# A two-layer hybrid attention step: first attention in two key passes, layer-1 modulation later, units reordered

### What is the reference?

```python
def _layer(x, mod, norm_g, w_in, q_g, k_g, conv_w, conv_b, pool_w, pool_scale, w_out, angs, ctx_k, ctx_v):
    shift, scl, gate = jnp.split(mod, 3, axis=-1)
    xn = _rmsnorm(x, norm_g) * (1 + scl) + shift
    proj = xn @ w_in
    q, k, v, z_a, h_c, b_c, c_c, z_c, u_p, z_p = jnp.split(proj, SPLIT_IDX, axis=-1)
    ...
    attn = _attend(q, k_all, v_all) * jax.nn.silu(z_a)
    conv = b_c * _short_conv(c_c * h_c, conv_w, conv_b) * jax.nn.silu(z_c)
    pool = _pool_mix(u_p, pool_w, pool_scale) * jax.nn.silu(z_p)
    out = jnp.concatenate([attn, conv, pool], axis=-1) @ w_out
    return x + gate * out, k, v

    # reference(): for both layers
    mod = (jax.nn.silu(c) @ w_ada[l] + b_ada[l])[:, None, :]
    ...
y_prompt, y_sample = _rmsnorm(h, final_g), _rmsnorm(z, final_g)
```

### Which lines change?

The first stage makes the keys of two latent groups (3 and 1) instead of four. The first attention takes the keys of those two groups for three heads, then all keys of the fourth head, then the remaining keys of the three heads; partial sums are held in borrowed buffers (`part`, `psums`). The keys of the other two groups are made at the start of that attention, with their normalised rows in a borrowed buffer (`xnq`). The six pieces of layer-1 modulation move to the fourth stage with attention (four of them) and the fifth (two); their weights pass through a buffer of four pieces instead of eight, so that the second half of a piece is loaded only after the first half was multiplied. Of the three stages in PAIRED only the fifth attention stays. Seven of the eight final output products are begun with seven of their eight terms before the last head is ready (OA), and ended with the eighth. In the last group VectorE adds the second half of each row instead of GpSimd. All unit lists are rewritten in another order.

```diff
-K0 = [("K", 0, g) for g in (0, 1, 2, 3)]
+K0 = [("K", 0, g) for g in (3, 1, 0, 2)]
...
-FIRST_KEYS = (12, 13, 14, 15, 8, 9, 10, 11, 0, 1, 2, 3, 16, 17)
-LAST_KEYS = (4, 5, 6, 7)
-PAIRED = (S0[2], S0[3], S1[0])
+FIRST_KEYS = {S0[0]: (12, 13, 14, 15, 4, 5, 6, 7), S1[0]: (12, 13, 14, 15, 8, 9, 10, 11, 0, 1, 2, 3, 16, 17)}
+LAST_KEYS = {S0[0]: (0, 1, 2, 3, 8, 9, 10, 11, 16, 17), S1[0]: (4, 5, 6, 7)}
+PAIRED = (S1[0],)
+FIRST_READY = {S0[0]: K0[1], S1[0]: K1[2]}
 SHORT = [(P0, j, (0, 1)) for j in range(4)], [(P1, j, (0, 1)) for j in range(4)]
 LONG = {t: [(t, j, ALL_KEYS) for j in range(4)] for t in LATENT}
 SEGMENTS = dict(LONG)
 SEGMENTS[S0[1]] = LONG[S0[1]][0:2] + SHORT[0] + LONG[S0[1]][2:4]
-SEGMENTS[S1[0]] = [(S1[0], 0, FIRST_KEYS), (S1[0], 1, FIRST_KEYS), (S1[0], 2, FIRST_KEYS + LAST_KEYS), (S1[0], 3, ALL_KEYS),
-                   (S1[0], 0, LAST_KEYS), (S1[0], 1, LAST_KEYS)]
+SEGMENTS[S0[0]] = ([(S0[0], j, FIRST_KEYS[S0[0]]) for j in (0, 1, 2)] + [(S0[0], 3, FIRST_KEYS[S0[0]] + LAST_KEYS[S0[0]])]
+                   + [(S0[0], j, LAST_KEYS[S0[0]]) for j in (0, 1, 2)])
+SEGMENTS[S1[0]] = [(S1[0], 0, FIRST_KEYS[S1[0]]), (S1[0], 1, FIRST_KEYS[S1[0]]), (S1[0], 2, FIRST_KEYS[S1[0]] + LAST_KEYS[S1[0]]), (S1[0], 3, ALL_KEYS),
+                   (S1[0], 0, LAST_KEYS[S1[0]]), (S1[0], 1, LAST_KEYS[S1[0]])]
...
-MODS = in_groups(mod_units(0, (4, 5))) + in_groups(mod_units(1, range(6)))
-QA, QB, QD = query_units(S0[0], [("KT", K0[3])]), query_units(S0[1]), query_units(S0[2])
+MODS = in_groups(mod_units(0, (4, 5)))
+MODS1 = in_groups(mod_units(1, range(4))), in_groups(mod_units(1, (4, 5)))
+QA, QB, QD = query_units(S0[0], [("KT", K0[1])]), query_units(S0[1]), query_units(S0[2])
...
+    (None, [("WQ", 0), ("MA", 0, 0, 0), ("MA", 0, 0, 1), ("MT", 0, 0), ("MA", 0, 1, 0), ("S", K0[0]), ("MA", 0, 1, 1), ("S", K0[1]), ("MA", 0, 2, 0),
+        ("XE", K0[0]), ("MA", 0, 2, 1), ("MA", 0, 3, 0), ("Y", K0[0]), ("MT", 0, 1), ("MA", 0, 3, 1), ("MT", 0, 2), ("N", K0[0], 0), ("MT", 0, 3),
+        ("N", K0[0], 1), ("Y", K0[1]), ("N", K0[0], 2), ("N", K0[0], 3), ("KV", K0[0], 0), ("KV", K0[0], 1), ("KX", K0[0]), ("RM", K0[0]),
+        ("N", K0[1], 0), ("N", K0[1], 2), ("N", K0[1], 1), ("N", K0[1], 3), ("XE", K0[1]), ("KX", K0[1]), ("KV", K0[1], 0), ("WF", 0),
+        ("KV", K0[1], 1), ("KT", K0[0]), ("RM", K0[1]), ("KC", K0[0]), ("RL", K0[3]), ("KC", K0[1]), ("Q", S0[0], 0), ("KT", K0[1]), ("RM", S0[0]),
+        ("Q", S0[0], 1), ("QC", S0[0], 0), ("Z", S0[0], 0), ("Z", S0[0], 1), ("QC", S0[0], 1), ("Z", S0[0], 2), ("QT", S0[0], 0), ("Q", S0[0], 2),
+        ("QT", S0[0], 1), ("Z", S0[0], 3), ("Q", S0[0], 3), ("QC", S0[0], 2), ("QC", S0[0], 3), ("S", K0[2]), ("QT", S0[0], 2), ("QT", S0[0], 3),
+        ("S", K0[3])]),
+    (S0[0], [("N", K0[2], 0), ("Y", K0[2]), ("RL", S0[1]), ("XE", K0[2]), ("N", K0[2], 1), ("N", K0[2], 2), ("N", K0[2], 3), ("KV", K0[2], 0),
+        ("Y", K0[3]), ("KV", K0[2], 1), ("N", K0[3], 0), ("XE", K0[3]), ("idle", 4), ("N", K0[3], 1), ("RM", K0[2]), ("N", K0[3], 2),
+        ("N", K0[3], 3), ("KC", K0[2]), ("KV", K0[3], 0), ("XH", S0[0]), ("CK", 0), ("H", S0[0]), ("KT", K0[2]), ("RM", K0[3]), ("KV", K0[3], 1),
+        ("KC", K0[3]), ("f", S0[0], "zp1"), ("f", S0[0], "zp0"), ("f", S0[0], "u1"), ("KT", K0[3]), ("by", 26), ("f", S0[0], "u0"),
+        ("f", S0[0], "h0"), ("f", S0[0], "c0"), ("f", S0[0], "h1"), ("f", S0[0], "c1"), ("XH", S0[1]), ("PO", S0[0], 1), ("f", S0[0], "zc0"),
+        ("f", S0[0], "b0"), ("PO", S0[0], 0), ("idle", 4), ("f", S0[0], "zc1"), ("f", S0[0], "b1"), ("idle", 8), ("Y", S0[1]), ("MA", 0, 4, 0),
+        ("H", S0[1]), ("N", S0[1], 0), ("N", S0[1], 1), ("MA", 0, 4, 1), ("N", S0[1], 2), ("N", S0[1], 3), ("Q", S0[1], 0), ("Q", S0[1], 1),
+        ("Z", S0[1], 0), ("RM", S0[1]), ("QC", S0[1], 0), ("QC", S0[1], 1), ("Z", S0[1], 1), ("idle", 2), ("Z", S0[1], 2), ("idle", 12),
+        ("MT", 0, 4), ("QT", S0[1], 0), ("Q", S0[1], 2), ("Z", S0[1], 3), ("QT", S0[1], 1), ("Q", S0[1], 3), ("MA", 0, 5, 0), ("MA", 0, 5, 1),
+        ("MT", 0, 5), ("QC", S0[1], 2), ("f", S0[1], "zp1"), ("f", S0[1], "zp0"), ("QC", S0[1], 3), ("QT", S0[1], 2), ("S", P0), ("f", S0[1], "u1"),
+        ("f", S0[1], "u0"), ("QT", S0[1], 3), ("f", S0[1], "h0"), ("f", S0[1], "c0"), ("f", S0[1], "h1"), ("f", S0[1], "c1"), ("PO", S0[1], 1),
+        ("f", S0[1], "zc0"), ("f", S0[1], "b0"), ("PO", S0[1], 0)]),
...
+        ("QT", S0[3], 1), ("MA", 1, 0, 0), ("Q", S0[3], 3), ("MA", 1, 0, 1), ("f", S0[3], "zp1"), ("QC", S0[3], 2), ("f", S0[3], "zp0"),
+        ("QC", S0[3], 3), ("f", S0[3], "u1"), ("QT", S0[3], 2), ("idle", 8), ("MT", 1, 0), ("MA", 1, 1, 0), ("QT", S0[3], 3), ("f", S0[3], "u0"),
+        ("MA", 1, 1, 1), ("f", S0[3], "h0"), ("f", S0[3], "c0"), ("f", S0[3], "h1"), ("f", S0[3], "c1"), ("PO", S0[3], 1), ("f", S0[3], "zc0"),
+        ("MA", 1, 2, 0), ("f", S0[3], "b0"), ("MA", 1, 2, 1), ("MT", 1, 1), ("PO", S0[3], 0), ("f", S0[3], "zc1"), ("f", S0[3], "b1"), ("idle", 2),
+        ("MA", 1, 3, 0), ("MT", 1, 2), ("S", K1[1]), ("MA", 1, 3, 1), ("MT", 1, 3), ("S", K1[0])]),
...
+        ("QT", S1[0], 0), ("Z", S1[0], 1), ("idle", 8), ("QC", S1[0], 1), ("MA", 1, 4, 0), ("Q", S1[0], 2), ("idle", 8), ("MA", 1, 4, 1),
+        ("QT", S1[0], 1), ("MA", 1, 5, 0), ("QC", S1[0], 2), ("MT", 1, 4), ("Q", S1[0], 3), ("MA", 1, 5, 1), ("QC", S1[0], 3), ("idle", 2),
+        ("MT", 1, 5), ("Z", S1[0], 2), ("QT", S1[0], 2), ("QT", S1[0], 3)]),
...
+        ("PO", S1[1], 1), ("F", P1, 3), ("f", S1[1], "zc0"), ("F", P1, 1), ("f", S1[1], "b0"), ("PO", S1[1], 0), ("f", S1[1], "zc1"),
+        ("f", S1[1], "b1"), ("OA", S1[1], 0, 0), ("OA", S1[1], 0, 1), ("OA", S1[1], 1, 0), ("OA", S1[1], 1, 1)]),
+    (None, [("OA", S1[1], 2, 0), ("OA", S1[1], 2, 1), ("OA", S1[1], 3, 0), ("AT", S1[1], 3), ("O", S1[1], 0, 0), ("O", S1[1], 0, 1),
+        ("O", S1[1], 1, 0), ("O", S1[1], 1, 1), ("O", S1[1], 2, 0), ("O", S1[1], 2, 1), ("O", S1[1], 3, 0), ("O", S1[1], 3, 1), ("F", S1[1], 0),
+        ("F", S1[1], 1), ("F", S1[1], 2), ("F", S1[1], 3)]),
...
+TAIL_BANKS = (0, 1, 5, 4, 4)
...
+        psums = T("psums", [128, 3, 2, 4], F32)
...
+        xnq = qg[:, 2, :, :].rearrange("p g (k n) -> p (g k) n", n=512)
...
-        part = [lastf[:, 3056 + 520 * j:3056 + 520 * (j + 1)].rearrange("p (v i d) -> p v i d", v=2, i=4) for j in range(2)]
+        part = {S0[0]: [kvp[:, 0:1024].bitcast(F32)] + [mixf[:, 2, 2 * h:2 * h + 2, :].rearrange("p a b -> p (a b)").bitcast(F32) for h in range(2)],
+                S1[0]: [lastf[:, 3056 + 512 * j:3056 + 512 * (j + 1)] for j in range(2)]}
         fgb = xb[:, 15, :]
         sth = uph[:, 0:16]
         strips = gbc[:].rearrange("p (s c) -> p s c", s=2)
+        strip1 = kvp[:, 0:1024].bitcast(F32)
         wp = wo[:].rearrange("p k c -> p (k c)").bitcast(F32).rearrange("p (s c) -> p s c", s=8)
+        wp1 = qg[:, 2, :, :].rearrange("p a b -> p (a b)").bitcast(F32).rearrange("p (s c) -> p s c", s=4)
+
+        def piece(l, k):
+            return wp1[:, k % 4, :] if l else wp[:, k, :]
+
+        def strip(l, n):
+            return strip1 if l else strips[:, MOD_ORDER.index((l, n)) % 2, :]
...
+        def acc_by(t, nn):
+
+            return "dve_acc" if t == S1[1] and nn else "pool_acc"
...
+            def out_begun(t, i, nn):
+
+                if (i, nn) == (0, 0):
+                    e.wait_ge(*at("d_wo", t[1]))
+                    for j in range(4):
+                        if j != last_head(t):
+                            e.wait_ge(*at("dve_am", t, j))
+                    e.wait_ge(*at("dve_mix", t, 6))
+                    e.wait_ge(*at("dve_mix", t, 7))
+                    e.wait_ge(*at("pool_mix", t, 1))
+                b = take((t, "o", i, nn), ("dve_om", t, i, nn))
+                for n, k in enumerate([k for k in range(8) if k != last_head(t)]):
+                    first(e.matmul(banks[b], lhsT=(mix(t)[:, k, :] if k < 4 else feats(t, k - 4))[:, i * 128:(i + 1) * 128],
+                                   rhs=wo[:, k, nn * 512:(nn + 1) * 512], start=(n == 0), stop=False, skip_group_check=True))
+                    if n % 2 or n == 6:
+                        yield
+
+            def out_ended(t, i, nn):
+
+                if (i, nn) == (0, 0):
+                    e.wait_ge(*at("dve_am", t, last_head(t)))
+                k = last_head(t)
+                e.matmul(banks[bank_of[(t, "o", i, nn)]], lhsT=mix(t)[:, k, i * 128:(i + 1) * 128], rhs=wo[:, k, nn * 512:(nn + 1) * 512],
+                         start=False, stop=True, skip_group_check=True).then_inc(*up("acc", t, "o", i, nn))
+                yield
+
             def out_unit(t, i, nn):
+                if (t, i, nn) in BEGUN:
+                    yield from out_ended(t, i, nn)
+                    return
...
+                        if kt in FIRST_KEYS.get(t, ()):
+                            wait_once(("act_kt", FIRST_READY[t]))
+                            if kt >= 16:
+                                wait_once(("act_ck", t[1]))
```

(51 more changed lines are left out.)

118 lines of the change are left out of this document (78 added, 40 removed).

### Where does the old version spend its time?

The page is one execution under the profiler, slowest core; times in us unless marked ns, Lnnn a source line. Parts: engine busy times, 40 slices in busy tenths (PEclk is TensorE's granted clock), DMA queues, the critical chain, the costliest instruction groups (busy, mean ns, idle before and its releaser), DMA issues.

```text
span 1178.7 us, 20877 instructions; the slowest of 8 cores (1159.1 to 1178.7 us)
## 1 busy us (share of the span) xinstructions
PE 901.1 (76%) x7932; PEld 435.8 (37%) x7932; DVE 525.1 (45%) x943; ACT 628.9 (53%) x792; POOL 357.3 (30%) x411
## 2 busy tenths in 40 slices
PE   1555469897979979987887875667767768997985
PEld 0244224443344444433443443333433335433332
DVE  0056335342644646653554433432325264665353
ACT  0164135663655546556677857545754535645651
POOL 2035231121314314602441532332221322532414
PEclk9988679996979979998999887968988878999997
DMA  8980944556700000020000690000400001100011
GB/s 211 274 203 1 143 152 144 161 148 75 66 19 1 19 10 19 37 108 10 1 1 1 95 202 19 1 9 1 100 1 1 1 1 36 69 23 1 21 71 72
DMA packets 41300, 74.55 MB, mean 63 GB/s; under 512 B 8880, under 2 KB 17328, under 8 KB 41200
## 3 DMA queue, kind: packets, MB, share of 16 engines
q1 hardware_dynamic: 27600, 53.12, 14.7%
q0 software_dynamic: 13600, 20.09, 11.1%
HBM read 79.90 MB, written 9.45 MB: 76 GB/s over the span
## 4 chain that ended last, share of the span: by engine, by line
PE 52%; DVE 14%; issue 10%; ACT 9%; DMA 7%; POOL 5%; SPq 1%; DVEq 1%; ACTq 0%; POOLq 0%
PE pp L728 10%; PE pp L875 9%; PE pp L844 8%; PE pp L765 8%; ACT pt L1066 5%; PE pp L680 4%; DMA wo<-w_ada 4%; PE pp L701 3%; DMA xb<-xs 2%; PE pp L616 2%; PE pp L596 2%; PE pp L639 2%; ACT junk L936 1%; DVE R L1122 1%; POOL xb L1590 1%
## 5 line engine op out<-in xcount | busy, mean ns | idle before, releaser
L1066 ACT ACTIVATE pt<-pp 128x1024 bf16<-128x1024 f32 x448 | 448.2, 1023 | 300.5 <-PE pp L844 282.5
L728 PE MATMUL pp<-xn,wi 128*128 128x512 bf16 x672 | 173.5, 394 | 4.6 <-DVE R L1293 1.5
L844 PE MATMUL pp<-qg,kv 64*128 64x512 bf16 x576 | 109.6, 415 | 23.3 <-ACT pt L1066 21.8
L1590 POOL TENSOR_TENSOR xb<-R,xb 128x512 f32<-128x512 f32 x64 | 84.5, 1323 | 135.0 <-DVE R L1334 134.8
L875 PE MATMUL pp<-kv,pt 128*128 128x65 bf16 x2304 | 115.5, 201 | 6.4 <-DVE R L1413 4.4
L875 PEld LDWEIGHTS pp<-kv,pt 128*128 128x128 bf16 x2304 | 88.7, 101 | 75.0 <-issue 72.3
L1512 POOL TENSOR_SCALAR ss<-ss 128x8 f32<-128x8 f32 x42 | 13.0, 311 | 269.0 <-DVE ss L1160 269.0
L1334 DVE TENSOR_TENSOR R<-pp,gbc 128x512 f32<-128x512 f32 x64 | 43.9, 689 | 101.9 <-PE pp L765 92.5
L765 PE MATMUL pp<-wo,qg 128*128 128x512 bf16 x256 | 76.6, 408 | 12.0 <-DVE qg L1325 10.3
L728 PEld LDWEIGHTS pp<-xn,wi 128*128 128x128 bf16 x672 | 60.1, 100 | 65.4 <-issue 6.5
L701 PE MATMUL pp<-wi,xn 128*128 128x512 bf16 x224 | 60.5, 402 | 19.3 <-DMA wi<-w_in 17.2
(11 more groups left out here) (165 smaller groups left out, 1268.1 us busy)
## 6 DMA issues: line engine op xcount, KB each, us to landing
wo<-w_ada SPq DMA_DIRECT2D x96, 256.0 KB, 5.3
xb<-xs SPq DMA_DIRECT2D x5, 2048.0 KB, 13.5
wi<-w_in POOLq DMA_DIRECT2D x2, 3072.0 KB, 33.1
wi<-w_in POOLq DMA_DIRECT2D x4, 1024.0 KB, 17.8
ys<-xb SPq DMA_DIRECT2D x8, 512.0 KB, 2.6
mixf<-rows POOLq DMA_DIRECT2D x14, 256.0 KB, 7.5
gbc<-gsc SPq DMA_DIRECT2D x6, 512.0 KB, 4.4
xb<-xp SPq DMA_DIRECT2D x1, 2048.0 KB, 12.4
```

Source lines behind the costliest of these rows:

```text
L728: mm = first(e.matmul(banks[b], lhsT=wi[:, k, FEATS[name]:FEATS[name] + 128], rhs=xn_of(t)[:, k, :], start=(k == 0), stop=(k == 7)))
L844: mm = e.matmul(banks[st + ab], lhsT=KT[64 * ab:64 * ab + 64, kt * 128:(kt + 1) * 128], rhs=q[64 * ab:64 * ab + 64, j, :], start=True, sto ...
L1066: e.activation(out=pt[:, idx % NPT, :], in_=pp[:, st * 512:(st + 2) * 512], func=AF.Exp, scale=0.125)._wait_ge(*at("st", a, idx)).then_inc ...
L1590: e.tensor_tensor(out=x, in0=R3[:, m % 2, :], in1=x, op=ALU.add)._wait_ge(*at("dve_om", t, i, nn)).then_inc(*up("pool_acc", t, i, nn))
```

### How fast was the old version?

| | before |
|---|---|
| time, median of 3 | 1183.87 us (1183.65 to 1185.75) |
| profiled execution: time, span of its slowest core | 1180.31 us, 1178.7 us |
| PE busy | 901.1 us (76%) |
| ACT busy, of this the exponentials | 628.9 us (53%), 448.2 us |
| DVE busy | 525.1 us (45%) |
| POOL busy | 357.3 us (30%) |
| the chain that ended last | PE 52%, DVE 14%, issue 10%, ACT 9%, DMA 7%, POOL 5% |

### What was predicted before the run?

The prediction took TensorE, not kept fed, as the resource that counts where the change acts. Its terms, -27, +15, -30, +12, -5 and -8 us, summed to about -43 us, giving 1138 us, range 1105 to 1168 us.

### Did it help?

The edit saved 8.2% of the run time.

| | before | after |
|---|---|---|
| time, median | 1184.81 us (4 runs) | 1088.99 us (1087.17 to 1090.90, 4 runs) |
| span of the slowest core, profiled execution | 1178.7 us | 1086.4 us |
| PE busy, clock of that core | 901.1 us, 0.885 | 877.5 us, 0.927 |

The ratio is 0.9184, with a 95% interval of 0.9154 to 0.9215. All medians count every execution, while the ratios leave out those in which the four cores of one die ran slower at a lower clock.

The account below looks back on a forecast made before the run.

Parts of the forecast that it names:

- a few more: Across the rewritten unit lists: the reordered units may save a few us beyond the summed -43 us; no size given.
- The keys of two groups leave the first stage: Before the first attention: with two groups' keys left out, it begins some 25 to 30 us earlier, counted as -27 us.
- their products cost 15 us in the first attention: First attention: the moved key products are not saved and cost an estimated 15 us of TensorE there.
- Layer-1 modulation leaves the first attention: First attention: most modulation products and part of a 16.73 us DMA link leave, about 30 us off.
- It comes back with 12 us in two later stages: Fourth and fifth stage: modulation returns where TensorE idled 36 and 44 us per 150; half-piece load waits included, +12 us.
- one score set there gives 5 us: One score set instead of two, four banks for other units: neutral to slightly good, -5 us.
- The last outputs begun early: End: the 12.83 us output link shrinks to eighth terms, GpSimd additions go from eight to four; about 8 us less.
- The rival that was named for a slower kernel: Half-piece loads stall TensorE twelve times 5 us, exponentials stop overlapping scores; two stages grow 80 us, near 1200 us; slower 0.06.

### Why was the prediction wrong: the reordering counted as "a few more" was the largest term?

The main cause of the outcome is the new order of units in the fifth attention stage. It took that stage from 172.1 to 132.0 us. Put alone into the kernel before, it gave 1145.81 us in place of 1183.89 us (ratio 0.9674, 0.9630 to 0.9717); with that one list put back, the kernel after took 1124.28 us in place of 1088.99 us. (The list also takes in one small unit, the scaling of the second prompt group's rows, from the start of the next stage.) The second cause is the first attention in two key passes: with the keys of all four groups made ahead of it again, the kernel after took 1118.02 us.

The forecast was 1138 us, with a range of 1105 to 1168 us; the kernel took 1088.99 us. Its steps:

1. **The keys of two groups leave the first stage, which gets 27 us shorter; their products cost 15 us in the first attention.** The direction was right, and both sizes erred to the slow side. The first exponential came 36.3 us earlier (161.3 to 125.0 us). The moved products, 10.1 us of TensorE's time there, lengthened the first attention by 5.8 us on the slowest core (3.5 us by the medians of the eight cores) and not by 15: in an attention stage that still has gaps, part of added TensorE work is free. With the key products put back ahead of the attention the first exponential was at 163.0 us again. The net is about -30 us where I had -12.

2. **Layer-1 modulation leaves the first attention, -30 us.** Mis-sized. With neither the modulation nor the moved keys in it, that stage took 146.3 us, against 166.2 us before: 20 us less on the slowest core and 13.6 us less by the medians of the eight cores, and other units of it were reordered too. The 30 us had been in the stage: 23.1 us of layer-1 modulation products left it, and 8.1 us of waiting for modulation weights on the slowest core. But in the stage without them the scores waited 17.3 us for exponentials in place of 7.6 us, so that the time won on the weights was lost again.

3. **It comes back with 12 us in two later stages, and one score set there gives 5 us.** Too low: the third and fourth attention stage, where the modulation went, grew by 21.8 us together. One score set alone, in the kernel before, made the third 5.5 us longer, left the fourth as it was, and the time went up by 0.6% (1.0033 to 1.0082). What is left, some 16 us, goes with the modulation and the new lists: all six pieces hold 23.2 us of matmul time there and wait 11.6 us for their half-piece loads. The room was misread. I took idle times of 36 and 44 us from the stretches 600 to 750 us and 750 to 900 us, but the two stages lie at 521 to 651 us and 651 to 798 us and had 24.0 and 42.8 us, and 102 us of the second stretch belong to the fifth stage, into which no modulation went. Of the 66.7 us of idle time in the two stages only 9.2 us were used up, while TensorE's busy time grew by 31.0 us. How the 16 us split between modulation and lists was not isolated.

4. **The last outputs begun early, -8 us.** Right: -7.1 us. What ended last was, after the last products, the chain of multiply and addition on VectorE and GpSimd, as forecast.

5. **"The reordered units may give a few more."** This is the step that failed: a term put at some 3 us, with no row behind it, was the largest. The second, fifth and sixth attention stages lost 7.2, 40.1 and 9.3 us, 56.6 us in all, and in the fifth little but the order changed. The fifth alone is 40.1 of the 92.3 us between the two spans. I priced what the change moved between stages and never cut out the attention stage that had the most room; two thirds of one stretch that I read as room for the modulation belonged to it: TensorE was busy for 125.65 of 172.07 us there, at a clock of 0.83, with 13.4 us of waits for rotated queries and 11.4 us for halo rows in plain sight in the list of waits.

Where those 40 us come from was taken apart in the kernel before, in three steps of the fifth stage:

| the fifth stage with | length, us (all cores) | first 40 items, last 32 | TensorE idle, us | clock |
|---|---|---|---|---|
| the order of before | 172.1 (166.7 to 172.1) | 79.1, 92.9 | 46.4 | 0.83 |
| halo rows gathered earlier, more units between rotation and transpose | 156.8 (156.8 to 157.6) | 73.2, 83.6 | 36.7 | 0.87 |
| and ten feature units moved from its last 32 items to its first 40 | 142.8 (140.9 to 143.4) | 88.0, 54.8 | 29.4 | 0.91 |
| the whole new list | 131.5 (131.4 to 133.0) | 81.6, 49.8 | 19.6 | 0.92 |

(Halo rows are edge rows of neighbouring groups, which GpSimd collects. The third trace lacks some 15 matmul records on its slowest core; another core of it, with all records and the same length, had 27.8 us of idle time.) So 15 us are waits in line: a unit that stands too close behind the work of another engine stops everything behind it on TensorE, scores included. Another 14 us are the dealing of work. Before the features were moved, each of the last 32 items took 2.6 us and each of the first 40 took 1.8 us, while one exponential takes ScalarE 1.0 us: the last items carried more product work than ScalarE needed time for. And in the first 40 TensorE waited for exponentials (in the kernel before, for 9.4 of the 11.1 us of such waits in the stage). The last 11 us lie in the order of the rest (the gate unit first, outputs together), which no run isolated further.

Of the stage's 40.1 us, 16.3 are shorter matmuls, and they follow from the same thing. The stage has the same matmuls before and after (1150 and 1148), but their busy time fell from 125.65 to 109.31 us while the granted clock rose from 0.83 to 0.96. With the old list put back it fell to 0.84 again, so here the order, and with it the gaps, set the clock and not the other way round. After an idle time of 3.67 us eight matmuls of 512 columns took 3.44 us, 430 ns each, at the lower level of 1.2 GHz; in the whole stage the records of the 32 query products, which overlap, lasted 559 ns each before and 380 ns after (12.8 and 8.2 us of busy time in all). The Trainium skill (TensorE: Matmul & The Clock Gate, Part 1: The HAM clock gate) says that the throttled state is the default and that activity releases it. The runs of this case agree: the clock in the fifth stage went 0.83, 0.87, 0.91, 0.92 as TensorE's idle time there went from 46.4 to 36.7, 29.4 and 19.6 us (in the kernel after it is 0.96 at 22.7 us on the slowest core and 0.91 to 0.96 over the cores, so the tie is not exact). By the medians of the eight cores the clock there went from 0.84 to 0.93, and the busy time fell by some 13 us and not by 16.

The rival that was named for a slower kernel, half-piece loads that stall TensorE twelve times for 5 us and exponentials that no longer overlap, did not come: the loads cost 11.6 us in 5 waits, and one score set alone 5.5 us.

The sum by stretch: the start and the first attention gave -50.4 us where I had -42; the third and fourth stages +21.8 where I had +7; the end -7.1 where I had -8; and the three stages for which I had nothing gave -56.6 us. The priced steps together gave -35.7 us where I had -43, so with the unpriced stages as they were the kernel would have ended near 1149 us by this sum, inside the range. Apart from the list of the fifth stage, the two key passes and the single score set, the parts of the change were not tried alone; the -7.2 and -9.3 us of the second and sixth stage have no run of their own, and their cause stays open.

### What carries over to other kernels?

When a change rewrites the order of work, price each stage by its own idle time, its own waits and its own clock, and not only what moves from stage to stage: the largest term can be in a stage whose work stays the same. On an engine that takes its instructions in order, leave units between a producer on another engine and its consumer (here the waits were up to 4.6 us for a rotation and 8.5 us for a gather), and deal the fill-in work so that no part of a stage has more of it per item than the other. Idle time saved on TensorE came back here with half to two thirds as much again (16.3 us of shorter matmuls to 23.8 us of idle time on the slowest core, some 13 to 24 us by the medians of the eight), as the granted clock rose with it. And before a stretch is read as room, cut it at the borders of the stage that will use it.

### What did the runs show that I had not expected?

- The first stage was no shorter without the wait of 17.2 us for the gate weights. With four groups' keys ahead of the attention again, in an order of mine, and that wait gone, the first exponential still came at 163.0 us (157.8 to 163.0 us over the cores), with 15.1, 14.4 and 12.6 us of waits for three lines of VectorE (the rotated keys, the normalised rows, the rotated queries). Other waits took its place, and what the wait costs by itself was not measured.
- The kernel before had cores that differed by 20 us (spans of 1159.1 to 1178.7 us), the kernel after by 10 us (1076.4 to 1086.4 us). Since the slowest core counts, part of the gain is that the slow cores caught up: by the medians of the eight, the spans fell by 88 us, against 92.3 us for the slowest. Where the cores differed was the first stage and the first attention; in the latter the wait for modulation weights was 8.1 us on the slowest core and none on the three fastest.
- An added 10.1 us of TensorE work in the first attention cost 5.8 us on the slowest core and 3.5 us by the medians, at a clock of 0.93 against 0.91.
- Two sets of score banks against one, with two banks for the other units against four, is a difference of 0.6% for two stages; the number of score sets mattered far less than what stood in the lists.
